# Moving the third conditioning round of a convolution stage into the layer norm and the projection behind it

### What is the reference?

```python
sc = jax.nn.silu(c)
scc = jax.nn.silu(c_ctx)
for i in range(DEPTH):
    mod_lat = (sc @ ada_w[i] + ada_b[i])[:, None, :]
    mod_ctx = scc @ ada_w[i] + ada_b[i]
    sh1, sc1, g1, sh2, sc2, g2 = jnp.split(mod_lat, 6, axis=-1)
    ...

def conformer_conv(h, w_pw1, b_pw1, w_dw, b_dw, ln_g, ln_b, w_pw2, b_pw2):
    u = h @ w_pw1 + b_pw1
    a, g = jnp.split(u, 2, axis=-1)
    v = a * jax.nn.sigmoid(g)
    v = dwconv(v, w_dw, b_dw)
    v = jax.nn.silu(layernorm(v, ln_g, ln_b))
    return v @ w_pw2 + b_pw2
```

### What does the change do?

The convolution's stage keeps two of its three rounds, each behind two convolutions. The third round (`Ada(prog, 3, 4, ...)`) moves to the next stage. Three of its slices are loaded at the end of the convolution's stage into three slots of their own, which the convolution no longer needs; the other five are loaded in these slots when an earlier slice has been used. On TensorE, slices 0 and 1 lie behind the layer norm's sums of squares, slices 2 and 3 behind the spread of the inverse deviation, slices 4 to 7 behind the first two units of the projection; the turn lies behind unit 6. The copy of V for convolution 3 (`shift_chunk(3)`) is issued two slices earlier. Renamings are cut from the diff.

```diff
+        self.ada_landed = [nc_sem(f"ada_landed_late{s}") for s in range(3)]
...
     def load_rest(self, sp):
-        for n in range(ADA_RING, KD * self.rounds):
-            sp.wait_ge(self.used, n - ADA_RING + 1)
+        for n in range(self.n_slots, KD * self.rounds):
+            sp.wait_ge(self.used, n - self.n_slots + 1)
             self.load(sp, n)
 
...
     def multiply_slice(self, pe, n):
         k = n % KD
-        pe.wait_ge(self.landed[n % ADA_RING], 16 * (n // ADA_RING + 1))
+        pe.wait_ge(self.landed[n % self.n_slots], 16 * (n // self.n_slots + 1))
         for j in range(4):
             last = pe.matmul(self.products[n // KD][32 * j:32 * j + 32, :], self.prog.SC[:, k, :],
-                             self.ring[:, n % ADA_RING, j * 512:(j + 1) * 512], start=(k == 0), stop=(k == KD - 1))
+                             self.slots[n % self.n_slots][:, j * 512:(j + 1) * 512], start=(k == 0), stop=(k == KD - 1))
         last.then_inc(self.used, 1)
 
...
         ring = prog.at("ADAW_2", [P, ADA_RING, 4 * 512], F32, prog.small_end + 2 * 24576 - 8192)
-        ada = Ada(prog, 1, 4, ring, rows)
+        ada = Ada(prog, 1, 3, ring_of(ring), rows)
+        late_ring = prog.late_ring = [prog.at(f"ADAL{n}", [P, 4 * 512], F32, prog.arena + at)[:]
+                                      for n, at in enumerate((71392, 39392, 47584))]
...
             ada.load_first(sp)
             shift_chunk(2)
             for n in range(ADA_RING, KD * ada.rounds):
-                if n == KD + 2:
+                if n == KD:
                     shift_chunk(3)
                 sp.wait_ge(ada.used, n - ADA_RING + 1)
                 ada.load(sp, n)
+            sp.wait_ge(convolved, 3)
+            for n, slot in enumerate(late_ring):
+                sp.dma_start(slot, prog.dram["ada"][3 * KD + n]).then_inc(prog.ada_landed[n], 16)
 
...
             keep_chunk(0)
-            for i in range(ada.rounds):
-                keep_chunk(i + 1)
-                ada.keep_round(act, i)
+            keep_chunk(1)
+            ada.keep_round(act, 0)
+            keep_chunk(2)
+            keep_chunk(3)
+            ada.keep_round(act, 1)
...
-            ada.finish(dve, [(0, 2, 6), (1, 0, 2)], [(0, 1), (1, 0)]).wait()
+            ada.finish(dve, [(0, 2, 6)], [(0, 1)]).wait()
...
             convolve(0)
-            for i in range(ada.rounds):
-                convolve(i + 1)
-                ada.multiply_round(pe, i)
+            convolve(1)
+            ada.multiply_round(pe, 0)
+            convolve(2)
+            convolve(3)
+            ada.multiply_round(pe, 1)
...
-        reg = prog.region(prog.tmp, prog.top)
+        reg = prog.region(prog.arena + 58464, prog.arena + 71392)
         self.tmp = reg.take("TMP", [P, 2, TOK])
         self.full = reg.take("FULL", [P, 2, TOK])
+        reg = prog.region(prog.arena + 79584, prog.top)
         self.narrow = reg.take("NARROW", [P, 2, TOK // 4])
+        rows = reg.take("ADAR", [P, 512])
+        self.ada = Ada(prog, 3, 4, prog.late_ring, rows, [prog.PS[:, 2, 0:512]], prog.PS[:, 0, 0:192], landed=prog.ada_landed)
         self.spans = [(0, LAT, CLAT), (LAT, TOK, CCTX)]
...
             pe.wait_ge(self.squared, k + 1)
             sum_blocks(self.prog, pe, self.var, lambda a, b: self.tmp[:, k % 2, a:b], BOTH,
                        k == 0, k == KD - 1).then_inc(self.sq_summed, 1)
+
+        for n in range(2):
+            self.ada.multiply_slice(pe, n)
         pe.wait_ge(self.inverted, 1)
         spread_blocks(self.prog, pe, self.rstd, self.narrow[:, 1, :], BOTH).then_inc(self.rstd_done, 1)
+        for n in range(2, 4):
+            self.ada.multiply_slice(pe, n)
...
+def convolution_output(prog, g, gate, bias):
+    with prog.block(g.name) as block:
+        norm = LayerNormSilu(prog)
+        ada = norm.ada
+        psum_free, scaled = prog.sem("psum_free"), prog.sem("scaled")
+        tmp = norm.tmp
+        @block.sync
+        def _(sp):
+            for n in range(3, KD):
+                sp.wait_ge(ada.used, n - 2)
+                ada.load(sp, n)
+            for u in range(g.n):
+                load_ahead(prog, sp, g, u // 4, u % 4)
+        @block.scalar
+        def _(act):
+            norm.on_scalar(act)
+            for u in range(g.n):
+                split_hi_ahead(prog, act, g, u // 4, u % 4)
+                act.wait_ge(prog.unit_done, g.base + u + 1)
+                act.wait_ge(psum_free, u + 3)
+                for t, (a, b) in enumerate(BOTH):
+                    ins = act.activation(tmp[:, u % 2, a:b], prog.PS[:, u % 4, a:b], ACT.Identity, bias=bias(u, t), scale=gate(u, t))
+                ins.then_inc(scaled, 1)
+                if u == 0:
+                    ada.keep_round(act, 0)
+        @block.vector
+        def _(dve):
+            norm.on_vector(dve)
+            for u in range(g.n):
+                split_lo_ahead(prog, dve, g, u // 4, u % 4)
+                if u == g.n - 1:
+                    step = ada.finish(dve, [(1, 0, 2)], [(1, 0)])
+                dve.wait_ge(scaled, u + 1)
+                dve.tensor_tensor(prog.X[:, u, :], tmp[:, u % 2, :], prog.X[:, u, :], ALU.add).then_inc(psum_free, 1)
+            step.wait()
+        @block.tensor
+        def _(pe):
+            norm.on_tensor(pe)
+            pe.nop().then_inc(psum_free, 4)
+            multiply_first(prog, pe, g, prog.XNH, prog.XNL, lambda u: BOTH, psum_free, chunks_of(pe, norm))
+            for n in range(4, KD):
+                ada.multiply_slice(pe, n)
+            pe.wait_ge(ada.kept, 1)
+            for u in range(2, g.n):
+                multiply(prog, pe, g, u // 4, u % 4, prog.XNH, prog.XNL, BOTH, psum_free)
+                if u == 6:
+                    pe.wait_ge(psum_free, 4 + 5)
+                    ada.turn_round(pe, 0)
...
-    add("pw2", lambda: project(prog, gemms["pw2"], prog.XNH, prog.XNL, BOTH, mod(0, 2),
-                               lambda u, t: prog.G1B[:, bass.ds(u, 1), t],
-                               before=lambda: LayerNormSilu(prog)))
+    add("pw2", lambda: convolution_output(prog, gemms["pw2"], mod(0, 2), lambda u, t: prog.G1B[:, bass.ds(u, 1), t]))
```

More of the change, by code:

```diff
@@ L362, with ring_of, __init__ @@
 ADA_ROUNDS = 2 * ADA_SLICES // 4
+def ring_of(tile):
+    return [tile[:, s, :] for s in range(ADA_RING)]
 class Ada:
-    def __init__(self, prog, first, end, ring, rows, products=None, turned_at=None, sem=None):
+    def __init__(self, prog, first, end, ring, rows, products=None, turned_at=None, sem=None, landed=None):
         self.prog, self.first, self.rounds = prog, first, end - first
-        self.ring, self.rows = ring, rows
+        self.slots, self.rows = ring, rows
+        self.n_slots = len(ring)
         self.products = [prog.PS[:, 0, 0:512]] * self.rounds if products is None else products
@@ L376, in __init__ @@
         sem = sem or prog.sem
-        self.landed = [sem(f"ada_landed{s}") for s in range(ADA_RING)]
+        self.landed = [sem(f"ada_landed{s}") for s in range(self.n_slots)] if landed is None else landed
         self.used, self.kept, self.turned = sem("ada_used"), sem("ada_kept"), sem("ada_turned")
@@ L381, in load @@
     def load(self, sp, n):
-        sp.dma_start(self.ring[:, n % ADA_RING, :], self.src[KD * self.first + n]).then_inc(self.landed[n % ADA_RING], 16)
+        sp.dma_start(self.slots[n % self.n_slots], self.src[KD * self.first + n]).then_inc(self.landed[n % self.n_slots], 16)
     def load_first(self, sp):
-        for n in range(ADA_RING):
+        for n in range(self.n_slots):
             self.load(sp, n)
     def load_rest(self, sp):
-        for n in range(ADA_RING, KD * self.rounds):
-            sp.wait_ge(self.used, n - ADA_RING + 1)
+        for n in range(self.n_slots, KD * self.rounds):
+            sp.wait_ge(self.used, n - self.n_slots + 1)
             self.load(sp, n)
@@ L449, in condition @@
         reg = prog.region(prog.arena, prog.tmp)
-        ada = Ada(prog, 0, 1, reg.take("ADAW", [P, ADA_RING, 4 * 512]), reg.take("ADAR", [P, 512]))
+        ada = Ada(prog, 0, 1, ring_of(reg.take("ADAW", [P, ADA_RING, 4 * 512])), reg.take("ADAR", [P, 512]))
         @block.sync
@@ L1071, in window_qkv @@
         upper = lambda slot: PS[:, slot, 512:1024]
-        ada = Ada(prog, 4, ADA_ROUNDS, ring, V[:, 0, 0:512], [upper(2), upper(3)], PS[:, 2, 512:704])
+        ada = Ada(prog, 4, ADA_ROUNDS, ring_of(ring), V[:, 0, 0:512], [upper(2), upper(3)], PS[:, 2, 512:704])
         slices = {4: range(0, 4), 5: range(4, 7), 6: range(7, 10), 7: range(10, 13), 8: range(13, 16)}
```

### What did one profiled run look like?

How to read it: one execution, slowest core, us unless ns; L and a number is a source line. 1 busy time by engine, 2 the same in 40 slices (tenths; PEclk the granted TensorE clock), 3 DMA queues, 4 the chain that set the end, 5 groups by cost and what they waited for, 6 DMA issues and landing times. The chain is left out here.

```text
span 2685.5 us, 34858 instructions
## 1 busy us (share of the span) xinstructions
PE 2437.6 (91%) x14152; PEld 1744.2 (65%) x14152; DVE 1207.5 (45%) x1785; ACT 841.2 (31%) x1290; POOL 29.7 (1%) x57
## 2 busy tenths in 40 slices
PE   4988798999999989899899999987997889999987
PEld 2873376888888876567688888865885653333322
DVE  2598144553255323375465465654543332222223
ACT  3210145332133223276443244355434321000001
POOL 0000000000000000100000000000000000000000
PEclk7998798999999999899899999999999889999998
DMA  5137511121112222400223232210340359999996
GB/s 228 56 89 254 203 48 40 63 72 62 56 62 69 73 102 113 172 1 25 80 100 110 79 105 98 78 53 5 114 133 21 144 198 411 408 411 411 411 414 244
DMA packets 93555, 390.85 MB, mean 146 GB/s; under 512 B 9072, under 2 KB 33904, under 8 KB 65264
## 3 DMA queue, kind: packets, MB, share of 16 engines
q1 hardware_dynamic: 93424, 388.97, 38.9%
HBM read 380.22 MB, written 2.10 MB: 142 GB/s over the span
## 5 line engine op out<-in xcount | busy, mean ns | idle before, releaser
L278 PE MATMUL PS<-XNH,WHI 128*128 128x512 f32 (+1 forms) x1888 | 593.0, 358 | 26.0 <-DVE WLO L260 10.1
L260 DVE TENSOR_TENSOR WLO<-RAW,WHI 128x1024 fp32r<-128x1024 f32 (+3 forms) x226 | 279.2, 1236 | 722.6 <-ACT WHI L249 722.5
L278 PE MATMUL PS<-XNH,WLO 128*128 128x512 f32 (+1 forms) x1888 | 587.9, 355 | 0.0
L278 PE MATMUL PS<-XNL,WHI 128*128 128x512 f32 (+1 forms) x1888 | 587.3, 355 | 0.0
L249 ACT ACTIVATE WHI<-RAW 128x1024 fp32r<-128x1024 f32 (+3 forms) x226 | 241.5, 1068 | 890.5 <-PE PS L278 870.5
L278 PEld LDWEIGHTS PS<-XNH,WHI 128*128 128x128 f32 x1888 | 320.6, 189 | 86.6 <-issue 19.9
L278 PEld LDWEIGHTS PS<-XNL,WHI 128*128 128x128 f32 x1888 | 320.5, 189 | 52.6 <-issue 1.0
L278 PEld LDWEIGHTS PS<-XNH,WLO 128*128 128x128 f32 x1888 | 320.0, 189 | 51.8
L2565 PE MATMUL PS<-RAWM,XS 128*64 128x512 f32 x912 | 216.5, 602 | 19.0 <-DMA RAWM<-experts 18.3
L278 PE MATMUL PS<-HH,WHI 128*128 128x512 f32 (+1 forms) x528 | 158.4, 354 | 0.1
L278 PE MATMUL PS<-HH,WLO 128*128 128x512 f32 (+1 forms) x528 | 158.2, 354 | 0.0
(11 more groups left out here) (346 smaller groups left out, 2681.7 us busy)
## 6 DMA issues: line engine op xcount, KB each, us to landing
RAWM<-experts SPq DMA_DIRECT2D x171, 1024.0 KB, 16.2
ADAW<-ada SPq DMA_DIRECT2D x48, 1024.0 KB, 8.3
RAW<-up SPq DMA_DIRECT2D x88, 512.0 KB, 3.2
RAW<-down SPq DMA_DIRECT2D x32, 704.0 KB, 4.1
X<-experts SPq DMA_DIRECT2D x21, 1024.0 KB, 18.4
RAW<-pw SPq DMA_DIRECT2D x24, 512.0 KB, 3.4
V<-V SPq DMA_DIRECT2D x64, 101.0 KB, 2.6
RAW<-qkv SPq DMA_DIRECT2D x12, 512.0 KB, 3.3
```

The costliest lines, as they stand in the source:

```text
L260: dve.tensor_tensor(prog.WLO[:, at % SPLITS, 0:to.length], prog.RAW[:, at % RAWS, 0:to.length], f32(prog.WHI[:, at % SPLITS, 0:to.length]) ...
L278: last = pe.matmul(prog.PS[:, to, a:b], w, x[:, k, a:b], start=(k == 0 and n == 0), stop=(k == g.k - 1 and n == 2))
```

### What were the times without the change?

| | us |
|---|---|
| time, median of 3 runs | 2690.73 |
| the runs | 2690.73, 2686.09, 2698.99 |
| the profiled execution, its own time | 2687.36 |
| span of its profile | 2685.5 |
| TensorE matmul busy | 2437.6 (91%) |
| VectorE busy | 1207.5 (45%) |
| ScalarE busy | 841.2 (31%) |
| mean granted TensorE clock | 0.952 |

### What was expected?

The prediction took the conditioning rounds to be bound by waits for slices, with DMA engines full. Terms of -20.3 + 6.4 + 1.1 + 1 - 2.5 gave -14.3 us, hence 2676 us, between 2669 and 2683 us.

### What happened to the run time?

The edit hardly moved the run time (-0.35%).

| | before | changed |
|---|---|---|
| time, median of 20 runs, us | 2694.47 | 2687.11 |
| lowest to highest, us | 2686.09 to 2704.2 | 2677.86 to 2690.35 |
| the profiled execution, its span, us | 2685.5 | 2686.8 |
| TensorE matmul busy, us | 2437.6 | 2447.2 |
| mean granted TensorE clock | 0.952 | 0.952 |

The ratio of the changed kernel to the one before is 0.9965, with a 95% interval of 0.9954 to 0.9976: faster by 0.35%, or about 9 us (the medians differ by 7.4 us), and not by the 0.55% that was forecast. The two profiled executions alone would show no gain at all (2685.5 and 2686.8 us). They mislead: the one of before, with a time of 2687.36 us, lies near the low end of its runs, the one of the changed kernel, with 2688.61 us, above the median of its own.

What follows compares the result with a forecast made beforehand.

Steps and rivals of the forecast that it cites:

- The convolution's stage was to end 20.3 us earlier: Convolution's stage: with one round fewer, the round after convolution 3 finds a filled ring and takes 17.3 us, saving 20.3 us.
- The slices in the norm's waits: Layer norm and first unit: slices filling the gaps keep the clock up, saving an estimated 2.5 us.
- the weak place: Behind the first two units: the last slice's slot frees only after slice 4 is used, costing about 6.4 us more.
- The turn and a lower clock: Next stage: the moved round's turn adds 1.06 us, a lower clock behind the last slice's wait perhaps 1 us.
- -14.3 us: Whole change: the sum of the forecast's gains and costs, -20.3 + 6.4 + 1.1 + 1 - 2.5 us.

### Why the prediction missed its size

The forecast was 2676 us, 0.55% faster, within 2669 to 2683 us. Measured were 2687.11 us and 0.35%. That lies within half a per cent, to which the forecast gave a chance of 0.40 against 0.57 for more.

The main cause of the gain is that one round of products, paced by the loads of its 1 MiB slices, has left the convolution's stage: that stage ends about 17.8 us earlier. Over a third of it is given back in the next stage. With the moved round left out, the stretch from the layer norm to the next norm took 102.57 us, with it 108.77 to 109.66 us, so 6.2 to 7.1 us go back. The largest part given back is the wait for the last slice: with a slot of its own for that slice, unit 2 of the projection started 4.35 us behind the first two units and not 8.25 to 8.52 us. What remains, about 11.4 us over the stretch (203.95 us before, 192.6 us on average after), is 0.42% of the time and lies within the measured 0.24% to 0.46%. This mechanism was forecast; the sizes were not all.

Term by term, over three profiles of the changed kernel and two of the one before:

- The convolution's stage was to end 20.3 us earlier: it ended 17.8 us earlier (17.2 to 18.5 us). This is the step that failed. The second round did shrink, to 16.85 us in the first profile, but the forecast let the first round stay as it was and put the earlier copy of V at nothing. The first round took 19.0 to 19.4 us and not 16.5 to 16.9 us. The diff issues the copy of V two slices earlier, straight behind the round's last slice, which then came 3.9 to 4.1 us after the one ahead and not 2.5 us; with the copy alone put back it was 2.50 us again, and the round took 17.60 us. The round grew by 2.5 us on average, of which the late slice is some 1.5 us. The rest lies in the last products and the turn behind that slice, which ran at a granted clock of 0.50 to 0.62 and not 0.90 to 0.99; with the copy put back it was 0.79, so how much of this the copy causes stays open. The 20.3 us itself was read from a single profile: in the second one of before the round that left took 18.9 us.
- The slices in the norm's waits were to hide and to save 2.5 us by keeping the clock up: it was somewhat more. From the start of the norm to the end of the first two units it took 42.4 us and not 45.6 us, 3.2 us less. The granted clock during the first two units was 1.00 and not 0.90, and the spread took 2.00 us and not 3.67 us. With the moved round left out, the spread took 3.68 us again and the clock was 0.89.
- The last slice was to be the weak place, at 6.4 us: near, at 7.0 us (gaps of 8.25 to 8.52 us after, 1.41 to 1.43 us before).
- The turn and a lower clock were to cost 2.1 us: from unit 2 to the next norm it took 58.0 to 58.8 us and not 55.6 us, 2.7 us more on average. Here luck helped. Two of the three profiles ran these units at the quick pace of matmuls (see the last section), both of before at the slow one, worth about 1 us; at the same pace the cost is an estimated 3.2 to 3.4 us.

So of -14.3 us 11.4 us came. The first term alone misses by 2.5 us; the other three cancel to 0.4 us.

The time itself missed by 11.1 us, and the stretch explains only 2.9 us of it. Another 3.7 us is the time before: the forecast was counted from a median of 2690.73 us over three runs, and over 20 runs the median of before is 2694.47 us. With both, the forecast would be about 2682.6 us, still inside its range. The remaining 4.5 us lie outside the stretch, or in the scatter of the medians, and no run shows which. The pace of TensorE moves a whole execution by some 10 us, and its mix in the two sets of 20 runs is not known.

A rival explanation, that the change forces a slower pace on the program behind it, falls: the same changed kernel had a span of 2686.8, 2687.8 and 2676.3 us, with 2267, 2266 and 2310 matmuls between 500 and 900 us, a stretch that the change does not touch. That the change makes the slow pace more frequent there (two of three profiles, against none of two before) is not excluded by so few profiles.

### What carries over to other kernels?

A round of products paced by its loads can be worth moving into waits of another stage, but count each slice's load from the moment its slot is free: the one slice whose slot was freed only by its neighbour held TensorE for 3.11 us, and one more slot, taken from data that has been read, hid that here. When a diff also shifts an issue of copies, price it as a step of its own, by what is in flight at that moment. And compare a change of half a per cent by the stretch that it touches, over several profiles, not by two spans; look there too whether the matmuls of both kernels start at the same spacing.

### What was not expected of the hardware?

TensorE has two paces at the same granted clock. In the same program and the same 400 us at a granted clock of 1.00 (2.4 GHz), fully busy, it carried 2310 matmuls or 2266, 1.9% apart, which is 1.040 or 1.060 us per six matmuls. In the feed-forward layer both halves of these 400 us had the same pace in each of eight profiles: five were quick and three slow. The part of the program behind that layer's first unit then took 2251.3 to 2254.6 us in the five and 2263.6 to 2265.6 us in the three, so that some 10 us, as much as the change brings, come and go with it.

The pace does not belong to an execution or to a kernel. The kernel before ran units 2 to 7 of the second projection at the slow pace in both its profiles and the feed-forward layer at the quick one; the changed kernel's first profile did it the other way round. What draws the pace no run here shows.
